# First stage scales rows before the weight remainder and puts those products last; state-space chunks and their norm one output group sooner

### Which function is being tuned?

```python
def rms_norm(x, g):
    y = xf * lax.rsqrt(jnp.mean(xf * xf, axis=-1, keepdims=True) + EPS)
    return (y * g.astype(jnp.float32)).astype(x.dtype)

for i in range(DEPTH):                       # DEPTH = 2
    h = rms_norm(x, g_mix[i])
    (a_q, a_k, a_v, s_z, s_x, s_b, s_c, s_dtf, s_dtb,
     c_q, c_k, c_v, d_uv) = jnp.split(h @ w_in[i], offsets, axis=-1)
    ...
    o_b = bidir_ssd(s_z, s_x, s_b, s_c, s_dtf, s_dtb, ...)   # 4 heads, chunks of 128, both directions
    ...
    branches = jnp.stack([o_a, o_b, o_c, o_d], axis=2)
    gates = jax.nn.sigmoid(h @ w_branch_gate[i]).reshape(b, s, N_BRANCHES, D_MODEL)
    merged = jnp.sum(gates * jnp.einsum('bsnc,ncd->bsnd', branches, w_branch[i]), axis=2)
    x = x + merged @ w_out[i]
```

### What does the change do?

In tile 0 of the first stage VectorE now scales the rows first, then makes the weight remainder `w_lo`, then the row remainders; ScalarE makes the row high parts before the high part of tile 1; TensorE does high x high of all blocks, then waits for `w_lo`, then does high x `w_lo`, then `h_lo` x high. Small products of the identity with itself (`keep_clock`) are put ahead of the sums (8), behind them (3) and behind the spread (6); their results are not used. In the mixer the four units of the state-space branch start at slots 47, 51, 55, 59 where they started at 48, 52, 56, 60, and their norm's steps are one slot earlier.

```diff
--- before.py
+++ after.py
@@ -318,11 +318,14 @@
                 lead.act_start(act)
             ring.high(act, n0)
             for n, t in enumerate(tiles):
+                inside = lead and lead.rest_inside and n == lead.tile
+                if inside:
+                    lead.act_main(act)
                 if n + 1 < count or following:
                     ring.high(act, n0 + n + 1)
                 if whole and n + 2 < count:
                     ring.high(act, n0 + n + 2)
-                if lead and n == lead.tile:
+                if lead and n == lead.tile and not inside:
                     lead.act_main(act)
                 if t.pre_act:
                     t.pre_act(act)
@@ -346,7 +349,8 @@
             v.order = Order(dve, sig("dve_order"))
             if lead:
                 lead.dve_start(dve)
-            ring.rest(dve, n0)
+            if not (lead and lead.rest_inside):
+                ring.rest(dve, n0)
             for n, t in enumerate(tiles):
                 if lead and n == lead.tile:
                     lead.dve_main(dve)
@@ -480,7 +484,14 @@
                 for out, steps in groups:
                     st, mv, of_w = steps[kt]
                     pe.matmul(out, st[0], mv[0], start=(kt == 0), stop=False)
-                    pe.matmul(out, st[of_w], mv[not of_w], start=False, stop=False)
+                    if not lead.rest_inside:
+                        pe.matmul(out, st[of_w], mv[not of_w], start=False, stop=False)
+            if lead.rest_inside:
+                pe.wait_ge(*ring.lo_ready(n0 + n))
+                for kt in range(KT):
+                    for out, steps in groups:
+                        st, mv, of_w = steps[kt]
+                        pe.matmul(out, st[of_w], mv[not of_w], start=False, stop=False)
             if raw:
 
                 pe.wait_ge(*summed.ge(first[n]))
@@ -518,7 +529,7 @@
             for n, t in enumerate(() if whole else tiles):
                 if lead and n == lead.tile:
                     lead.pe_before_tile(pe)
-                pe.wait_ge(*(ring.hi_ready(n0 + n) if n == after_rows else ring.lo_ready(n0 + n)))
+                pe.wait_ge(*(ring.hi_ready(n0 + n) if n == after_rows or lead and lead.rest_inside and n == lead.tile else ring.lo_ready(n0 + n)))
                 if t.needs:
                     pe.wait_ge(*t.needs)
                 if lead and n in ((lead.tile, lead.tile + 1) if raw else (lead.tile,)):
@@ -560,6 +571,12 @@
         sig.stage_end()
 
 
+def keep_clock(pe, v, bank, n):
+
+    for _ in range(n):
+        pe.matmul(bank[:, 0:P], v.ident[:], v.ident[:], start=True, stop=True)
+
+
 class Norm:
 
 
@@ -568,7 +585,7 @@
 
 
 
-    tile, raw, behind, whole_stage = 0, False, 0, False
+    tile, raw, behind, whole_stage, rest_inside = 0, False, 0, False, False
 
     def __init__(self, v, turn, gains, sq, dense=None, groups=None):
         def sig(name):
@@ -958,6 +975,8 @@
 class StartNorm(Norm):
 
 
+    rest_inside = True
+
     def added(self, kt):
         return self.loaded[kt // 2]
 
@@ -983,6 +1002,12 @@
     def pe_before_tile(self, pe):
         pe.wait_ge(*self.rstd_made)
         self.spread_to(pe, self.bank, self.v.rstd)
+        keep_clock(pe, self.v, self.v.ps[5], 6)
+
+    def dve_main(self, dve):
+        self.scale(dve)
+        self.v.ring.rest(dve, 0)
+        self.low(dve)
 
     def act_main(self, act):
         v = self.v
@@ -1269,7 +1294,9 @@
         for i in range(2):
             pe.matmul(v.ps[3 + i][:], table[:], onehot[:, i * S:(i + 1) * S], start=True, stop=True).then_inc(*made.inc())
         pe.wait_ge(*early.ge(48))
+        keep_clock(pe, v, v.ps[5], 8)
         norm.sums(pe)
+        keep_clock(pe, v, v.ps[5], 3)
 
     @block.scalar
     def _(act):
@@ -1308,7 +1335,7 @@
     GQA = tuple((22 + 2 * u, 23 + 2 * u, 24 + 2 * u, 26 + 2 * u, 26 + 2 * u) for u in range(8))
     CONV = (18, 19, 21, 22, 30, 32)
     CONV_GATE = (19, 20, 22, 23, 31, 33)
-    SSM = (48, 52, 56, 60)
+    SSM = (47, 51, 55, 59)
 
     def __init__(self, v):
         nc, sig = v.nc, v.sig
@@ -1426,7 +1453,7 @@
             if slot == at + 2:
                 self.ssm_rows(pe, j)
                 self.ssm_states(pe, j)
-        if slot == 68:
+        if slot == 67:
             self.y_squares(pe)
 
     def act_mid(self, act, slot):
@@ -1491,11 +1518,11 @@
             if slot == at + 2:
                 self.ssm_exps(act, j)
                 self.ssm_start_exp(act, j)
+        if slot == 66:
+            self.y_square(act)
         if slot == 67:
-            self.y_square(act)
-        if slot == 68:
             self.roots(act, "y_norm", 1, 256, self.decay[0:1], (self.v.ps[4],))
-        if slot == 70:
+        if slot == 69:
             self.y_high(act)
 
     def dve(self, dve, slot):
@@ -1554,9 +1581,9 @@
         for j, at in enumerate(self.SSM):
             if slot == at:
                 self.ssm_operands(dve, j)
+        if slot == 68:
+            self.y_scale(dve)
         if slot == 69:
-            self.y_scale(dve)
-        if slot == 70:
             self.y_low(dve)
 
     def pool(self, pool):
```

### What does the profiler show before the change?

One profiled execution on the slowest core, in us unless ns is written; L12 is line 12 of the kernel. 1 busy time (PEld: TensorE's weight loads), 2 busy tenths in 40 slices (PEclk: granted clock), 3 DMA queues, 4 the chain that ended last, 5 costly groups with the idle time before them and its releaser, 6 DMA issues.

```text
span 3271.6 us, 40558 instructions
## 1 busy us (share of the span) xinstructions
PE 3224.2 (99%) x16642; PEld 2307.8 (71%) x16642; DVE 1709.6 (52%) x2646; ACT 1154.5 (35%) x1803; POOL 78.8 (2%) x78
## 2 busy tenths in 40 slices
PE   8999999999999999999999999999999999999998
PEld 6778886444448778886444438777888888888887
DVE  4775742212137775653222237447666676686665
ACT  5653322000025654323010125455333355452323
POOL 0000000000000000000000000111000010010000
PEclk9999999999999999999999999999999999999999
DMA  6122268999984112268999992321322222223231
GB/s 201 47 65 81 81 249 349 427 426 427 427 353 133 60 57 80 81 251 319 419 427 427 427 396 84 117 78 54 105 99 97 97 91 65 78 90 103 91 103 65
DMA packets 277078, 623.97 MB, mean 191 GB/s; under 512 B 11216, under 2 KB 208624, under 8 KB 228000
## 3 DMA queue, kind: packets, MB, share of 16 engines
q1 hardware_dynamic: 276368, 621.06, 50.1%
q10 hardware_dynamic: 528, 0.32, 0.0%
HBM read 612.93 MB, written 8.42 MB: 190 GB/s over the span
## 4 chain that ended last, share of the span: by engine, by line
PE 89%; DVE 6%; ACT 2%; DMA 2%; issue 1%; POOL 0%; POOLq 0%; DVEq 0%; SPq 0%; ACTq 0%
PE bank L2696 19%; PE bank L546 17%; PE bank L548 16%; PE bank L547 16%; PE bank L2681 4%; DMA expert_w<-in_w_exp_down 2%; PE bank L1729 1%; DVE w_lo L208 1%; PE bank L2736 1%; PE bank L1693 1%; PE bank L2737 1%; PE bank L3114 1%; PE bank L3164 1%; PE bank L3187 1%; ACT w_hi L200 1%
## 5 line engine op out<-in xcount | busy, mean ns | idle before, releaser
L546 PE MATMUL bank<-h_hi,w_hi 128*128 128x512 f32 x1648 | 653.0, 396 | 2.0 <-DVE w_lo L208 1.8
L548 PE MATMUL bank<-h_hi,w_lo 128*128 128x512 f32 x1648 | 642.4, 390 | 0.0
L547 PE MATMUL bank<-h_lo,w_hi 128*128 128x512 f32 x1648 | 641.8, 389 | 0.0
L208 DVE TENSOR_TENSOR w_lo<-w_raw,w_hi 128x2048 fp32r<-128x2048 f32 (+3 forms) x209 | 423.9, 2028 | 141.5 <-ACT w_hi L200 140.7
L2696 PE MATMUL bank<-expert_w,gathered 128*64 128x512 f32 x2016 | 443.5, 594 | 5.2 <-DMA expert_w<-in_w_exp_up 5.2
L200 ACT ACTIVATE w_hi<-w_raw 128x2048 fp32r<-128x2048 f32 (+3 forms) x209 | 355.8, 1702 | 236.8 <-PE bank L548 200.2
L546 PEld LDWEIGHTS bank<-h_hi,w_hi 128*128 128x128 f32 x1648 | 309.5, 188 | 80.1 <-issue 13.4
L548 PEld LDWEIGHTS bank<-h_hi,w_lo 128*128 128x128 f32 x1648 | 309.3, 188 | 65.9
L547 PEld LDWEIGHTS bank<-h_lo,w_hi 128*128 128x128 f32 x1648 | 309.7, 188 | 63.5 <-issue 1.9
L2696 PEld LDWEIGHTS bank<-expert_w,gathered 128*64 128x64 f32 x2016 | 141.4, 137 | 285.2 <-issue 268.2
L2696 PE MATMUL bank<-expert_w,hidden_t 128*64 128x512 f32 x1024 | 224.1, 594 | 4.7 <-DMA expert_w<-in_w_exp_down 4.7
(11 more groups left out here) (488 smaller groups left out, 4773.2 us busy)
## 6 DMA issues: line engine op xcount, KB each, us to landing
expert_w<-in_w_exp_up SPq DMA_DIRECT2D x64, 2048.0 KB, 23.7
expert_w<-in_w_exp_gate SPq DMA_DIRECT2D x62, 2048.0 KB, 24.3
expert_w<-in_w_exp_down SPq DMA_DIRECT2D x62, 2048.0 KB, 25.5
w_raw<-in_ffn_w_up SPq DMA_DIRECT2D x44, 1024.0 KB, 4.9
w_raw<-in_w_branch_gate SPq DMA_DIRECT2D x64, 512.0 KB, 3.7
w_raw<-in_ffn_w_down SPq DMA_DIRECT2D x22, 1024.0 KB, 4.8
w_raw<-in_w_in SPq DMA_DIRECT2D x20, 1024.0 KB, 5.1
w_raw<-in_hgrn_w_in SPq DMA_DIRECT2D x16, 1024.0 KB, 5.1
```

Of the source, the lines that this page charges most:

```text
L208: dve.tensor_tensor(self.w_lo[n % 2][:, 0:e], self.raw[n % self.RAW][:, 0:e], self.w_hi[n % 2][:, 0:e].bitcast(F32), ALU.subtract).then_in ...
L546: pe.matmul(out, st[0], mv[0], start=(j == 0), stop=False)
L547: pe.matmul(out, st[0], mv[1], start=False, stop=False)
L548: last = pe.matmul(out, st[1], mv[0], start=False, stop=(j == len(g.steps) - 1))
```

### What were the times without the change?

| | us |
|---|---|
| median time | 3275.19 |
| the profiled execution: its time / its span | 3273.68 / 3271.6 |
| TensorE busy (products) | 3224.2 (99%) |
| VectorE busy / ScalarE busy | 1709.6 (52%) / 1154.5 (35%) |
| granted TensorE clock, mean | 0.996 |
| table product L1270, end | 10.16 |
| row sums of squares L974, start and length | 12.53, 1.84 |
| spread of the reciprocal roots L632, start and length | 14.93, 2.08 |
| first product of tile 0 (L482), start | 20.25 |
| one product of L482 until 23.4 / after | 0.63 / 0.39 |

### What was predicted before the run?

TensorE was taken as busy nearly all the time, so only its waits could be won. From 3275.2 us, 3.5 won in the first stage and 3.6 lost in the mixer gave likeliest 3275 us, range 3270 to 3279.

### Did it help?

Change in run time: +0.23%.

The changed kernel takes 3284.58 us (median of 12 runs, 3279.05 to 3288.8); the kernel before took 3276.24 us in the same comparison (12 runs, 3273.3 to 3282.16). The ratio is 1.0023, 95% interval 1.0014 to 1.0032: 8.3 us by the medians, slower. That lies above the range of the prediction.

A forecast was written before the change was run, and what follows sets the result against it.

The forecast's parts named there:

- a wait of 2.3 us for the weight tile behind the units: Mixer, units 1 and 2 together: next weight tile due after 8.0 us, its remainder at 10.3, so TensorE waits 2.3 us.
- 0.7 + 0.9 us of waits: Mixer, units 1 and 2: the waits that TensorE was said to have there before the change.
- 0.7 lost: Mixer, units 1 and 2: new wait of 2.3 us against 0.7 + 0.9 before, counted as 0.7 us lost per layer.
- the mixer's sum: Mixer: 0.7 (weight tile), 0.6 (cumulated rows) and 0.5 (squares), together 1.8 us lost per layer, 3.6 in both.
- slow products in view for the first stage: First stage: if the added products stay slow, they delay sums and spread by up to 1.7 us.
- For the cumulated rows 0.6 us: Mixer: cumulated rows ready near 303.7 us, a projection ends at 303.1, so 0.6 us lost per layer.
- for the squares 0.5: Mixer: the norm's squares are wanted right behind a projection, 0.5 us lost per layer.
- The way to the slower side: Slow added products cut the first stage's gain to 1 us; norm's table loads delay another weight tile, 1.5 a layer: 3281 us.
- a gain of 3.5 us: First stage: with the weight remainder behind scaling, tile ends at 28.8 to 31.2 us, not 32.93; 3.5 us won.
- VectorE's row remainders were taken as the last link: First stage: from scaling's start VectorE needs 5.35 + 2.29 + 4.9 = 12.5 us, then TensorE's last pair 0.7.
- the added products did not help the sums: First stage: scaling starts 1.6 us sooner, or about 3 us if added products raise the clock for sums and spread.
- the slow case: First stage: the added products stay slow and delay both sums and spread by up to 1.7 us.

### Why was the prediction wrong?

**The main cause.** The state-space units, one output group sooner, put their work on ScalarE and VectorE directly ahead of the parts of the next weight tile but one. At the busiest place (end of unit 1, start of unit 2) TensorE then waits 2.4 us for the weight remainder in each layer. With the mixer's change alone the kernel took 3285.65 us, 8.9 us more than before in the same comparison (3276.74), which is the whole loss (the full change, first stage and mixer: 3284.58 against 3276.24). With the full change and one thing more, the tile's high part made ahead of the unit's work on ScalarE, it took 3276.39 us, the time of before. The first stage's change alone took 3273.51 us against 3276.74, and the interval of that ratio (0.9990 to 1.0007) holds no change.

**The wait at the busy place: right in size, wrong in what it was compared with.** The prediction forecast a wait of 2.3 us for the weight tile behind the units; the trace shows 2.36. But it took off 0.7 + 0.9 us of waits that it supposed at the same place before. The 0.9 us wait for `w_lo` came from the list of the whole span and does not stand there: of 297 to 420 us and of 1290 to 1400 us that list holds only the 0.7 us for `merged`, and both waits of 0.9 us lie behind 1960 us. So "0.7 lost" should have been 1.7 by the listed waits (2.36 - 0.7). The distance from the products of unit 1 to those of unit 2 grew by 2.8 us, from 18.01 to 20.77. Between units 0 and 1 of the kernel before, with the same groups between and no wait, it is 16.67; so the kernel before lost 1.3 us there, and the changed one 4.1: the wait, and the next point.

**The term that the mixer's sum left out: a wait can cost more than its length.** After the 2.4 us the products of 128x512 started 0.43 us apart, not 0.23, for 3.1 us; seven of them cost 1.5 us more. The granted clock of 345 to 355 us was 0.83, where the kernel before had 1.00. The prediction had slow products in view for the first stage and put them at nothing in the mixer, without a reason. It happened in three of four passes: in both layers of the changed kernel, and in one of two with the mixer's change alone. With the wait filled by unused products the pace stayed and the distance fell from 20.77 to 19.32 us in both layers; the one unfilled pass that kept its pace has 19.37. The time of the filled kernel, 3283.77 us, did not show it. The Trainium skill, in "TensorE: Matmul & The Clock Gate", section "What's actually happening", says that the default state is throttled and activity releases the throttle, with two states, 1.2 and 2.4 GHz. The trace agrees on the two states: 0.43 and 0.23 us per product, and nothing between for more than one of them.

**The small waits: near.** For the cumulated rows 0.6 us was forecast, 0.65 came; for the squares 0.5, and 0.4 came. The forecast missed 0.7 us per layer between unit 0's rows and its products, where the next weight tile was again held by ScalarE's exponentials and came just too late (a listed wait of 0.3 us). In all the units lost 5.0 us per layer where 1.8 were forecast, 10 us in the profiled execution, and 8.9 by the timing of the mixer's part alone. In the pass that kept its pace they lost 3.6, so the waits by themselves were forecast at half of their cost.

**The way to the slower side that the prediction named** ended at 3281 us, and the time came out above it. Its first half happened: the added products mostly stayed slow and took the first stage's gain. Its second did not: it let the table loads of the branch's norm hold back one more weight tile, and no wait for a weight tile is listed there, behind the last unit.

**The first stage: a gain of 3.5 us was forecast.** Alone, its change measured between 3.3 us faster and 2.3 us slower, and its trace in the changed kernel ends 0.6 us later than before. Two steps of the forecast failed. One: VectorE's row remainders were taken as the last link, so that the tile would end 13.2 us behind the start of scaling. It took 15.0 us in the changed kernel (18.34 to 33.33) and 15.0 in the kernel with the first stage alone (15.92 to 30.89); before it was 14.0 (18.70 to 32.74). But all 32 products that need `w_lo` or a row remainder now stand behind `w_lo`, which was ready at 25.9 us, and 32 x 0.23 us = 7.4 lead to 33.3 us, as measured; before, 16 of them were laid between the high products and ran from 20.8 us on. That costs 1 us of what the sooner scaling gives. Two: the added products did not help the sums in three of four profiles. They ran at 0.24 us a pass from 9.8 to 13.6 us and held the sums back until 13.40, though the squares were ready at 11.84; the pace rose only behind the spread, near 18 us (12 passes in 1.71 us). In the fourth profile, of the kernel with the first stage alone, it rose ahead of the sums (0.95 us in place of 1.71), and the stage ended at 30.9 us, 1.8 us ahead of the kernel before. How often that happens is open. For the slow case the prediction's own terms gave an end of the tile at 32.0 us (18.7 - 1.6 + 1.7 + 13.2), which its range of 28.8 to 31.2 left out. The Trainium skill, in the same section of "TensorE: Matmul & The Clock Gate", calls the count of slow products at a kernel's start run-variable. These profiles agree, by one of four.

**What stays open.** The profiled execution of the changed kernel lags by 15.4 us at its end, 4.7 of them gained outside the first stage and the units (2.5 and 2.1 us, and 0.1 between). They arose in and near the experts, with low stretches of the clock that move from profile to profile, and this execution was the slowest of twelve. Whether the change has a part in them was not tried apart; the kernel with the high part made first took 3276.39 us, the time of before, without any change there, which speaks against a large one. Why the clock kept its pace in one of the four passes is open too.

### What carries over to other kernels?

When side work is moved by one slot in the fixed order of the engines, look at what stands behind it in each engine's queue, not only at what it feeds: here the kernel before shows no wait for the units' results, and the next products did come to wait for the weight tile queued behind them. Take waits to be set against a new one from the same stretch, never from a total of the span. And price a standstill of TensorE at its length plus a possible slow run behind it; at a wait of 2.4 us, moving the operation that holds up the chain (here one copy of 1.3 us, into 7.1 us of idle time) took 8.2 us off the program by the medians (6.2 by the traces), and filling the wait 0.8, which is within the scatter.

### What did the runs show of the hardware?

- Behind a standstill of 2.4 us the clock fell to half in three of four passes. Behind the gaps of 0.65 and 0.7 us in the mixers it never did in these profiles. In the changed kernel's layer 0 the pace was back at 353.06, 3.1 us after the wait ended.
- The clock also fell with no standstill. In the kernel before it was 0.76 from 500 to 510 us (the window below, third number from its end) while TensorE was busy throughout, and no wait of TensorE is listed from 480 to 515 us; from 494.54 to 499.74 us it ran 40 passes of 16 columns or of one, and the products of 128x512 behind them took 0.63 us. In the kernel with the filled wait the products slowed at 2012.53 us (0.39 to 0.63 us each), behind 24 passes of two columns (2008.68 to 2011.41); in the kernel before such a run at 2002.48 us had no slow products behind it.

```profile
500.00:510.00 10.00, 10.00 (x36) 7.49 (x37) 6.93 (x19) 4.87 (x10) 0.00 (x0) 0.76 0.95 389
```

- A TensorE that is busy by its profile need not reach the full clock: in the changed kernel it ran from 5.8 to 16.4 us with no gap above 0.3 us, and the eight passes of its sums, at 13.4 us, still took 1.71 us, against 0.95 in the profile where the pace had risen. The windows print a granted clock of 1.00 over the start of the kernel before, while its products take 0.63 us in place of 0.39; there the products' own times have to be read.
- ScalarE's and VectorE's work came in the order of the program in every stretch looked at: the high part of a weight tile stood behind four exponentials (344.07 to 347.09 us), though its data lay ready: where ScalarE's list had it first, it was made at 337.46. The Trainium skill says the same in "PSUM — Partial Sum Buffer", section "Engine vs sequencer instructions": the queues of these engines are strict first in, first out.
